# Waits per quarter of a filler panel's split, and VectorE's output add ahead of the next group's decay sum

**Profile.** One profiled execution on the slowest core, in us unless ns is written; L12 is line 12 of the kernel. 1 busy time (PEld: TensorE's weight loads), 2 busy tenths in 40 slices (PEclk: granted clock), 3 DMA queues, 4 the chain that ended last, 5 costly groups with the idle time before them and its releaser, 6 DMA issues.

```text
span 3551.5 us, 82491 instructions
## 1 busy us (share of the span) xinstructions
PE 3330.1 (94%) x37052; PEld 3021.4 (85%) x37052; DVE 2160.9 (61%) x3328; ACT 1566.0 (44%) x2410; POOL 181.9 (5%) x254
## 2 busy tenths in 40 slices
PE   8999999899889999999999999999898889899998
PEld 7888988889878888888888888988888888888987
DVE  8555755556557888885555444355565656556565
ACT  5433333344434444444434444333554445545433
POOL 0000000000000000000001110011110111100010
PEclk9999999999999999999999999999999999999999
DMA  5544644764435555555544333344333233333364
GB/s 197 203 171 170 216 162 170 267 233 168 169 119 179 190 190 189 190 204 190 187 146 148 135 126 128 131 153 164 126 135 103 103 118 123 122 107 123 109 220 154
DMA packets 94399, 571.58 MB, mean 161 GB/s; under 512 B 12688, under 2 KB 20912, under 8 KB 32096
## 3 DMA queue, kind: packets, MB, share of 16 engines
q1 hardware_dynamic: 80496, 511.85, 41.1%
q0 software_dynamic: 13552, 54.46, 4.5%
HBM read 535.98 MB, written 30.28 MB: 159 GB/s over the span
## 4 chain that ended last, share of the span: by engine, by line
PE 79%; DVE 10%; ACT 6%; issue 3%; DMA 2%; POOL 0%; SPq 0%; DVEq 0%; ACTq 0%; POOLq 0%
PE banks L292 16%; PE banks L293 8%; PE banks L1042 4%; PE banks L2170 3%; PE banks L316 3%; PE banks L317 3%; PE banks L318 3%; PE banks L1043 3%; PE banks L1044 3%; PE banks L279 3%; PE banks L2171 3%; PE banks L2172 3%; PE banks L280 3%; PE banks L281 3%; PE banks L2392 2%
## 5 line engine op out<-in xcount | busy, mean ns | idle before, releaser
L259 DVE TENSOR_TENSOR w_lo<-ring,w_hi 128x2048 fp32r<-128x2048 f32 x274 | 628.6, 2294 | 427.9 <-ACT w_hi L253 427.7
L253 ACT CAST w_hi<-ring 128x2048 fp32r<-128x2048 f32 x274 | 523.2, 1910 | 235.7 <-PE banks L293 99.3
L292 PE MATMUL banks<-x_two,w_hi 128*128 128x512 f32 x1408 | 490.6, 393 | 0.0
L293 PE MATMUL banks<-x_two,w_lo 128*128 128x256 f32 x1408 | 395.2, 281 | 0.0
L2170 PE MATMUL banks<-XK,w_hi 128*128 128x256 f32 x1024 | 312.6, 305 | 61.4 <-DVE w_lo L2226 60.9
L1042 PE MATMUL banks<-x_two,w_hi 128*128 128x256 f32 x1152 | 348.3, 302 | 15.4 <-DVE w_lo L1109 15.1
L2226 DVE TENSOR_TENSOR w_lo<-ring,w_hi 128x512 fp32r<-128x512 f32 x316 | 208.8, 687 | 217.3 <-ACT w_hi L2183 215.9
L1043 PE MATMUL banks<-x_two,w_hi 128*128 128x256 f32 x1152 | 330.6, 287 | 0.0
L1044 PE MATMUL banks<-x_two,w_lo 128*128 128x256 f32 x1152 | 330.0, 286 | 0.0
L292 PEld LDWEIGHTS banks<-x_two,w_hi 128*128 128x128 f32 x1408 | 264.4, 188 | 58.2
L2171 PE MATMUL banks<-XK,w_hi 128*128 128x256 f32 x1024 | 294.8, 288 | 0.2 <-issue 0.2
(11 more groups left out here) (570 smaller groups left out, 7781.9 us busy)
## 6 DMA issues: line engine op xcount, KB each, us to landing
ring<-in_w_up SPq DMA_DIRECT2D x88, 1024.0 KB, 4.8
ring<-in_w_dil SPq DMA_DIRECT2D x72, 1024.0 KB, 5.0
mod_ring<-in_w_mod SPq DMA_DIRECT2D x48, 1024.0 KB, 8.0
ring<-in_w_logit SPq DMA_DIRECT2D x48, 1024.0 KB, 4.9
ring<-in_w_down SPq DMA_DIRECT2D x44, 1024.0 KB, 4.8
ring<-in_w_delta SPq DMA_DIRECT2D x32, 1024.0 KB, 4.9
ring<-in_w_out SPq DMA_DIRECT2D x32, 1024.0 KB, 4.9
ring<-in_w_na SPq DMA_DIRECT2D x32, 1024.0 KB, 4.8
```

The source lines that it names most:

```text
L253: nc.scalar.copy(w_hi[:, s, 0:w], ring[:, s, 0:w]).then_inc(S("panel_hi"), 4)
L259: nc.vector.tensor_tensor(w_lo[:, s, 0:w], ring[:, s, 0:w], w_hi[:, s, 0:w].bitcast(F32), ALU.subtract).then_inc(S("panel_split"), 1)
L292: nc.tensor.matmul(out_ap, hi, both, start=first_, stop=False)
L293: return nc.tensor.matmul(out_ap[:, 0, :], lo, both[:, 0, :], start=False, stop=last_)
```

**Timings so far.**

| | before |
|---|---|
| median of 3 runs | 3552.73 us |
| profiled execution | 3553.27 us |
| its span | 3551.5 us |
| mean granted TensorE clock | 0.979 |
| TensorE matmul busy | 3330.1 us (94%) |
| VectorE busy | 2160.9 us (61%) |
| ScalarE busy | 1566.0 us (44%) |
| chain that ended last: PE, DVE, ACT | 79%, 10%, 6% |
| 122 to 965 us: span, TensorE busy | 843.0, 777.2 us |
| 2478 to 3387 us: span, TensorE busy | 909.0, 819.8 us |

**Task.**

```python
n = rms_norm(h, norm_mix_w); h = h + token_mixer(n, ...)        # delta rule + dilated attention
n = rms_norm(h, norm_ffn_w); h = h + conv_gated_mlp(n, ...)
# second block
S = S * wt[:, :, None, :] + sa[..., None] * bt[:, :, None, :] + vt[..., None] * kt[:, :, None, :]
y = jnp.einsum('bhij,bhj->bhi', S, rt)                          # RWKV-7 scan, both directions
merged = g_na * (b_na @ w_branch[0]) + g_pool * (b_pool @ w_branch[1]) + g_rw * (b_rw @ w_branch[2])
out = merged @ w_out
```

**Change tried.** Each quarter's subtraction now raises `panel_split` by one, and a whole panel's by four; the waits for whole panels count accordingly. In the interleaved panels (`mix_pe`, `fill_pe`) TensorE waits at each quarter for that quarter's split, instead of once for the whole panel. In the second recurrence, VectorE's adding of the outputs (`yacc`) stands ahead of the filler turn and of the next group's decay sum (`cumulate`), instead of behind them. In the first recurrence a chain wait (`ch(last)`) follows the `shift` subtractions. The diff, cut; all other waits on `panel_split` are rescaled in the same manner:

```diff
 def dve_split(dve, p, w=KT * P):
-                                ALU.subtract).then_inc(S("panel_split"), 1)
+                                ALU.subtract).then_inc(S("panel_split"), 4)
 def project(pe, p, rhs, out_ap, tiles=KT, ready=None, middle=None):
-        pe.wait_ge(S("panel_split"), at(p, 3))
+        pe.wait_ge(S("panel_split"), at(p, 3, 1, 4))
...
 def mix_pe(pe, seg):
         for n in range(MIX0[seg], MIX0[seg + 1]):
-            pe.wait_ge(S("panel_split"), at(p, 3))
             pe.wait_ge(S("proj_read"), at(p, 1))
             for q in range(4):
+                pe.wait_ge(S("panel_split"), at(p, 2, 1, 4) + q + 1)
                 if q == 0 and n in MODS:
...
 def mix_dve(dve, seg):
-                    last = nc.vector.tensor_tensor(w_lo[:, s, c], ring[:, s, c], w_hi[:, s, c].bitcast(F32), ALU.subtract)
-                    if q == 3:
-                        last.then_inc(S("panel_split"), 1)
+                    nc.vector.tensor_tensor(w_lo[:, s, c], ring[:, s, c], w_hi[:, s, c].bitcast(F32),
+                                            ALU.subtract).then_inc(S("panel_split"), 1)
...
 def fill_pe(pe):
         for n in range(NF):
-            pe.wait_ge(S("panel_split"), at(p, 3))
             pe.wait_ge(S("proj_read"), at(p, 1))
             for q in range(4):
+                pe.wait_ge(S("panel_split"), at(p, 2, 1, 4) + q + 1)
                 if FILL[n][0] == "branch":
...
 def dve_quarter(dve, m, q):
-        last = nc.vector.tensor_tensor(w_lo[:, s, c], ring[:, s, c], w_hi[:, s, c].bitcast(F32), ALU.subtract)
-        if q == 3:
-            last.then_inc(S("panel_split"), 1)
+        nc.vector.tensor_tensor(w_lo[:, s, c], ring[:, s, c], w_hi[:, s, c].bitcast(F32),
+                                ALU.subtract).then_inc(S("panel_split"), 1)
...
 # the first recurrence, VectorE
-            nc.vector.tensor_tensor(shift[:, t], sums[:, 0, t]...
+            last = nc.vector.tensor_tensor(shift[:, t], sums[:, 0, t]...
+        ch(last)
...
 # the second recurrence, VectorE, slot G
             if inv:
                 masked(b, 1)
-            F(1)
-            if nx:
-                cumulate(b + 1)
             if late:
                 dve.wait_ge(S("rw_mm"), mm("y", s_))
...
                 last.then_inc(S("rw_dve"), 1)
                 vv.here("yacc", s_)
+            F(1)
+            if nx:
+                cumulate(b + 1)
             F(turns(i, "G") - 1)
```

More of the change, by code:

```diff
@@ L844, in delta_dve @@
         for t in range(TT):
-            nc.vector.tensor_tensor(shift[:, t], sums[:, 0, t].rearrange("p d (j c) -> p d j c", c=1).to_broadcast([P, 2, 4, CHUNK]),
+            last = nc.vector.tensor_tensor(shift[:, t], sums[:, 0, t].rearrange("p d (j c) -> p d j c", c=1).to_broadcast([P, 2, 4, CHUNK]),
                                     C("open").rearrange("p (d a c) -> p d a c", d=2, a=1).to_broadcast([P, 2, 4, CHUNK]),
                                     ALU.subtract)
+        ch(last)
         F(4)
@@ L2344, in program @@
         dve_order += [("state", s_, 1)] * first_ + [("xl", b, 0)] * inv + [("s0", it_)] * back + [("blo", it_ - 1)] * back2
-        dve_order += [("y", b, 1)] * inv + [("cum", b + 1)] * nx + [("yacc", s_)] * late
+        dve_order += [("y", b, 1)] * inv + [("yacc", s_)] * late + [("cum", b + 1)] * nx
         dve_order += [("xl", b, 1)] * inv + [("bonus", it_)] * bonus
@@ L3242, in load @@
             s = p[0] % 2
-            sp.wait_ge(S("panel_split"), at(p, 1))
+            sp.wait_ge(S("panel_split"), at(p, 1, 1, 4))
             sp.dma_start(ring[:, s, 0:w], panel).then_inc(S(f"panel_loaded{s}"), 16)
@@ L3339, in _ @@
         ch = Chain(dve, S("dve_chain"))
-        dve.sem_inc(S("panel_split"), 2)
+        dve.sem_inc(S("panel_split"), 8)
         start_dve(dve, ch)
```

**Estimate beforehand.** TensorE was taken to set the pace, its waits bounding the win at 69.0 + 6.1 + 34.9 = 110 us. Kept: 28 (second recurrence's panels) + 5 (output add) + 15 (first recurrence) = 48, so 3552.7 - 48 = 3505 us, range 3470 to 3533.

**Effect.** Faster: a run takes 2.6% less time than it did.

The changed kernel took 3461.22 us (median of 4 runs, 3455.42 to 3465.38) against 3551.78 us before on the same chip (median of 4): 90.6 us less, a ratio of 0.9743 with a 95% interval of 0.9721 to 0.9765. That is outside the predicted range, on the fast side. In the experiments the kernel before stands at 3551.5 us, the median of 13 runs.

What follows compares the result with a forecast made beforehand.

Steps and rivals of the forecast that it cites:

- the sum counted idle time alone: Both recurrences: the win is bounded by TensorE's waits for the split and the output add, 110 us, of which 48 stay.
- That part of the waiting returns downstream: Second recurrence: panel waits return at pair matmuls, 1.6 us in each of 16 groups, 26 us; others leave 28 of 69.
- The earlier output add keeps 5 us: Second recurrence: adding outputs earlier wins 5 of 6.1 us, as its matmuls end before it in most groups.
- The first recurrence keeps a bit under half of its waits, 15 us: First recurrence: of 34.9 us that TensorE waits behind the split, 15 us stay won.
- The way to a slower kernel: Second recurrence: nearly every wait returns, later decay sum adds 0.8 us in eight groups, about 3559 us; chance slower 0.02.

**Why the prediction was right in direction and too small in size.**

The prediction was 3505 us with a range of 3470 to 3533; measured were 3461.22 us, a gain of 90.6 us where 48 were forecast. The main cause of the gain is that TensorE no longer stops for a whole filler panel's split, and such a stop cost twice: the standing, and in many cases matmuls at half the clock behind it. In the second recurrence the profile after shows 42.9 us less idle time and 23.7 us less busy time for the same matmuls, in the first 19.9 and 8.5 us. With the waits per quarter in the second recurrence alone the kernel took 3498.27 us, 53 us less than before; with those of the first as well, 3475.49 us.

**The step that failed: the sum counted idle time alone.** The prediction took TensorE's waits for the split in both recurrences and for the output add, 69.0 + 34.9 + 6.1 us, as the most that could be won, and every matmul's duration as fixed. The page of the kernel before showed a mean granted clock of 0.979, and the prediction gave it no term. In the second recurrence the trace of before holds 13 stretches at half the clock (1.2 of 2.4 GHz), 64.9 us long in all; the trace after holds 5, 20.5 us. Half of the difference is 22.2 us, close to the 23.7 us by which the same matmuls became shorter. That standing still in the waits causes this, and not the chip or the run alone, was shown by giving TensorE spare matmuls during the waits of the kernel before: with every wait for the split kept in the program and 418 matmuls added, the half-clock time of this stage fell to 23.9 us, the real matmuls became some 19 us shorter, and the kernel took 3538.77 us against 3551.5 (ratio 0.9962 to 0.9997). With the clock's 23.7 + 8.5 = 32.2 us added, the forecast of 48 us would have been 80. Another 15 us came because more idle time stayed won than forecast (62.8 us instead of 48), and 6.5 us were lost in the other stretches, which makes the 88.5 us between the two profiled spans.

The Trainium skill, in "TensorE: Matmul & The Clock Gate", section "HAM oscillation — how this bites in real kernels", prices throttled time at (1 - 1.2/2.4) of its length, so half of it. By that rule the estimate for the second recurrence is (64.9 - 20.5) x 0.5 = 22.2 us, and this case's trace agrees, with 23.7 us measured.

**That part of the waiting returns downstream: right, but sized too large.** The prediction expected waits to come back at the pair matmuls of the next group, which read what VectorE's join `XF` leaves. It gave back 26 us there and took a third of the rest off for other followers that it did not name, 41 us of 69 together. Measured: 18.5 us came back at the pair matmuls (the wait for the join rose from 1.0 us to 19.5 us, 13 waits of 1.5 us where 16 of 1.6 us were estimated) and 13.4 us at a matmul that waits for a ScalarE copy, `iBC` (3.7 to 17.1 us). That is 31.9 us in all, so the idle time kept was 43 us, where the sum had 28 for the panels and 5 for the output add.

**The earlier output add keeps 5 us: too small.** With the output add put back behind the decay sum the kernel took 3475.49 us by the median, 14 us more than with the whole change, with runs that overlap; the second recurrence took 12.9 us more. In that kernel, with the panel waits gone, TensorE stood 7.9 us for the add instead of 6.1; the idle time that the move took away was 8.6 us. Busy time was 4.3 us less too, with 20.5 us at half the clock where there were 27.3, but 27.3 and 30.7 us were measured in two profiles of the same second recurrence, so this part is not shown to be the move's.

**The first recurrence keeps a bit under half of its waits, 15 us: too small, and a share without a row behind it.** The stage became 28.4 us shorter in the profile. Of 34.9 us of waiting 27.8 went, 7.6 came back as waiting for a weight transfer (11.3 to 18.9 us), and 8.5 us came from busy time. By the medians of two kernels that differ in the first recurrence's waits alone, both with the output add behind the decay sum, its share is 23 us (3498.27 to 3475.49).

**The way to a slower kernel did not come about.** The prediction's rival was that nearly every wait returns and that the decay sum, held back by the output add, lengthens the chain to the next group's matmuls by 0.8 us in eight groups, 6.4 us. The waits did not nearly all return (31.9 us of 75.1), and the wait for the join was 18.3 us with the decay sum first and 19.5 us with the output add first.

Two things stay open. The stretch between the recurrences, with the same work in every kernel, varied between 1382.0 and 1392.0 us from run to run, by busy time at a granted clock of 1.00, and no run here says why; it took 6.6 us off the gain in the profiled run. And that the busy time of the first recurrence fell through the clock alone was not isolated: its half-clock time fell from 44.4 to 30.7 us, half of which is 6.9 us of the 8.5. Its size is uncertain too: with the output add put back, which leaves the first recurrence as it is in the changed kernel, the profile shows 17.1 us at half the clock there and a stage of 806.8 us instead of 813.6.

**What to carry to other kernels.**

When TensorE sets the pace, price its wait by two numbers from the profile: its idle time, and half the time at half the clock that stands behind it; a stage with a granted clock under 1.00 can have this second term to win. Take the second as rough, since the same code stood 17.1 us at half the clock in one profile and 30.7 us in another. Split a wait to the size of what the next instructions read when the producer already works in such pieces. Then look for where the waiting engine meets its producers again: here 32 us of 75 came back. The slack of 0.25 us at the pair matmuls in the trace of before told the place of 18.5 of them; the other 13.4 us came back at a wait for ScalarE.

**What the runs showed of the hardware.**

A wait of 2.2 us was followed by matmuls at half the clock, as one of 4.8 us was, but a wait of 2.7 us was not. In the kernel before TensorE stood 2.22 us until 2637.05 us. The stretches of the wait, of the half clock that followed, and of the time after it:

```profile
2634.80:2637.00 2.20, 0.03 (x1) 0.00 (x0) 2.13 (x6) 0.57 (x2) 0.00 (x0) 1.00 0.00 0
2637.70:2641.10 3.40, 3.40 (x18) 3.40 (x17) 3.04 (x7) 0.00 (x0) 2.52 (x4) 0.50 0.89 298
2641.20:2645.00 3.80, 3.80 (x127) 3.60 (x127) 1.66 (x3) 1.84 (x4) 0.21 (x1) 1.00 0.41 140
```

In the kernel after, the wait of 2.57 us for the join that ended at 2822.72 us was followed by half the clock too, so a wait that comes back can bring this cost with it. One of 2.70 us that ended at 3175.44 us was not. The stretches behind the two:

```profile
2822.80:2826.10 3.30, 3.30 (x112) 3.30 (x112) 1.55 (x4) 0.59 (x1) 2.30 (x4) 0.50 0.49 135
```

```profile
3175.40:3179.00 3.60, 3.56 (x80) 3.50 (x81) 3.00 (x6) 2.06 (x4) 0.00 (x0) 1.00 0.02 5
```

The clock had only the two levels in the rows here, 0.50 and 1.00, and the means of 0.97 and 0.99 are made of them. The Trainium skill says the same in "TensorE: Matmul & The Clock Gate", Part 1, where the throttle ratio is called binary. Work added to an engine on the critical path, 418 matmuls put where it had stood still, did not make the kernel slower: 3538.77 us against 3551.5, with a granted clock of 0.984 to 0.989 against 0.979 to 0.983.
